# Ring places of the feed-forward weights, bias of the gate rows, and place of the last sample sums, in a one-layer decoder step

## What was changed

Three things are changed. First, all items from gu 0 on take the slot two further on, so gu 0 and gu 1 go where ada 14 and ada 15 were, and gu 2 and gu 3 where wo 0 and wo 1 were; the order of the queue stays. Second, the gates' biases are no longer loaded as four rows and added by a second TensorE product; they are loaded spread over 128 partitions into `gate_bc` itself (issued by ScalarE once the sample's query, which lies in the same place, has been read), and VectorE adds them with the 1. Third, TensorE forms the sample sums of the last gate-up chunk after step j = 3 of the down product, not after j = 1.

```diff
--- before.py
+++ after.py
@@ -69,6 +69,11 @@
           + [("ada", n) for n in range(ADA_EARLY, NADA - 2)] + [("wo", 0), ("wo", 1)] + [("ada", n) for n in range(NADA - 2, NADA)]
           + [("gu", n) for n in range(NGU)] + [("dn", n) for n in range(NDN)])
 PLACE = {item: n for n, item in enumerate(STREAM)}
+SLOT_OF, USES, LAST_IN = {}, {}, {}
+for _n, _item in enumerate(STREAM):
+    SLOT_OF[_item] = (_n + (2 if _n >= PLACE["gu", 0] else 0)) % RING
+    _before = [i for i in STREAM[:_n] if SLOT_OF[i] == SLOT_OF[_item]]
+    USES[_item], LAST_IN[_item] = len(_before), _before[-1] if _before else None
 
 
 SMALL = [("cs_all", (NT, ROPE)), ("cs_own", (ROPE,)), ("cs_s", (ROPE,)), ("causal", (RUN,)), ("halo_ok", (HALO,)),
@@ -174,7 +179,7 @@
 
         ident, ones = sb("ident", [P, P]), sb("ones", [P, P])
         sum32, head_sum = sb("sum32", [P, 32]), sb("head_sum", [P, H])
-        c_raw, cT, b_rows = sb("c_raw", [P, KD, 2]), sb("cT", [P, KD, 32]), sb("b_rows", [len(GATES), 512])
+        c_raw, cT = sb("c_raw", [P, KD, 2]), sb("cT", [P, KD, 32])
         b_cols, mod_tmp = sb("b_cols", [P, 6 * KD]), sb("mod_tmp", [P, 4, 2])
         ada_part, modT, gate_bc = sb("ada_part", [P, 2, 512]), sb("modT", [P, 6 * KD, 2]), sb("gate_bc", [P, 4, 512])
         u_own, mixT, mix_s = sb("u_own", [P, KD, TOWN]), sb("mixT", [P, KD, OWN]), sb("mix_s", [P, KD, 32])
@@ -263,16 +268,15 @@
             FREED["dn", n] = [(dn_sum, n + 1), (dns_used, n + 1)]
 
         def chunk(kind, n, *dims):
-            return of(ring[:, PLACE[kind, n] % RING], 0, *dims)
+            return of(ring[:, SLOT_OF[kind, n]], 0, *dims)
 
         def wait_chunk(eng, kind, n):
-            at = PLACE[kind, n]
-            eng.wait_ge(w_in[at % RING], 16 * (at // RING))
+            eng.wait_ge(w_in[SLOT_OF[kind, n]], 16 * USES[kind, n])
 
         w_early = [of(ring[:, k // 2], k % 2 * SLOT // 2, KD, 256) for k in range(ADA_EARLY)]
         w_ada = {n: chunk("ada", n, KD, 512) for n in range(ADA_EARLY, NADA)}
         w_cq = chunk("cq", 0, KD, QR)
-        uq_chunk = ring[:, PLACE["uq", 0] % RING]
+        uq_chunk = ring[:, SLOT_OF["uq", 0]]
         w_uq = of(uq_chunk, 0, KQ, H * (NOPE + ROPE))
         w_conv = [chunk("conv", n, KD, 512) for n in range(3)]
         w_o = [chunk("wo", n, KD, 512) for n in range(2)]
@@ -329,15 +333,14 @@
             @block.sync
             def _(sp):
                 def load(kind, n):
-                    at = PLACE[kind, n]
-                    for s, value in FREED[STREAM[at - RING]]:
+                    slot = SLOT_OF[kind, n]
+                    for s, value in FREED[LAST_IN[kind, n]]:
                         sp.wait_ge(s, value)
                     size = io["stream"][kind, n].shape[1]
-                    sp.dma_start(ring[:, at % RING, 0:size], io["stream"][kind, n]).then_inc(w_in[at % RING], 16)
+                    sp.dma_start(ring[:, slot, 0:size], io["stream"][kind, n]).then_inc(w_in[slot], 16)
 
                 sp.dma_start(c_raw[:], io["c_cols"]).then_inc(c_in, 16)
                 sp.dma_start(b_cols[:], io["b_cols"]).then_inc(c_in, 16)
-                sp.dma_start(b_rows[:], io["b_gates"]).then_inc(xn_in, 16)
                 for k in range(KD):
                     sp.dma_start(uT[:, k], io["x_cols"][:, k]).then_inc(x_in[k], 16)
                     sp.dma_start(w_early[k].rearrange("p k n -> p (k n)"), io["w_early"][k]).then_inc(x_in[k], 16)
@@ -515,6 +518,7 @@
                         act.wait_ge(sq_turned, 1)
                         act.activation(q_sT[:], ps[:, 7, 8:8 + KC], ACT.Copy)
                         act.activation(qr_sT[:], ps[0:ROPE, 7, 16:16 + H], ACT.Copy).then_inc(sqT_out, 1)
+                        act.dma_start(gate_flat, io["b_gates"][0].partition_broadcast(P)).then_inc(xn_in, 16)
                     for shift in SHIFT_AT.get(u, ()):
                         exponent(0, shift)
                 row_of_sums(12)
@@ -614,11 +618,7 @@
                 def gate_rows(n):
 
                     pe.wait_ge(mod_out, n + 1)
-                    pe.wait_ge(xn_in, 32)
-                    pe.matmul(ps[:, ada_bank(n), :], sum32[:, 0:1].to_broadcast([P, P]), ada_part[:, n % 2], start=True, stop=False)
-                    at = GATES[n]
-                    pe.matmul(ps[:, ada_bank(n), :], ident[0:len(GATES), at:at + 1].to_broadcast([len(GATES), P]), b_rows[:],
-                              start=False, stop=True).then_inc(bc_sum, 1)
+                    pe.matmul(ps[:, ada_bank(n), :], sum32[:, 0:1].to_broadcast([P, P]), ada_part[:, n % 2], start=True, stop=True).then_inc(bc_sum, 1)
 
                 def columns(n):
 
@@ -1064,6 +1064,7 @@
                         last.then_inc(dn_sum, 1)
                     if j == 1:
                         sample_sums(NGU - 2)
+                    if j == 3:
                         sample_sums(NGU - 1)
                 pe.wait_ge(hT_out, NGU)
                 for piece in range(len(DN_PIECES)):
@@ -1119,7 +1120,8 @@
                 def gate(n):
                     at = GATES[n]
                     dve.wait_ge(bc_sum, at + 1)
-                    ts(gate_bc[:, at], ps[:, ada_bank(n), :], 1.0, None, ALU.add).then_inc(bc_out, 1)
+                    dve.wait_ge(xn_in, 32)
+                    stt(gate_bc[:, at], ps[:, ada_bank(n), :], 1.0, gate_bc[:, at], ALU.add, ALU.add).then_inc(bc_out, 1)
 
 
                 for k in range(KD):
@@ -1515,7 +1517,7 @@
     b_cols = np.concatenate([np.ravel([(k, KD + k) for k in range(KD)]), np.ravel([[4 * b + m for m in range(4)] for b in LATE_BLOCK.values()])])
     common = {
         "b_cols": cols(a["b_ada"][0])[:, b_cols],
-        "b_gates": a["b_ada"].reshape(12, 512)[[LATE_BLOCK[n] for n in GATES]],
+        "b_gates": a["b_ada"].reshape(12, 512)[[LATE_BLOCK[n] for n in GATES]].reshape(1, -1),
         "w_early": blocks(a["w_ada"][0][:, early], 256),
         "w_ada": blocks(a["w_ada"][0], 512)[list(LATE_BLOCK.values())],
         "w_kv": by_rows(w_in[:, 3 * CONV + QR:]),
```

## What the kernel has to compute

```python
mod = (silu(c) @ w_ada + b_ada)[:, None, :]
sh_a, sc_a, g_a, sh_f, sc_f, g_f = split(mod, 6)
u = x * (1 + sc_a) + sh_a
# projections, short convolution, latent attention over u -> mix
a = mix @ w_o
x = layer_norm(ALPHA * x + (1 + g_a) * a, ln1_g, ln1_b)
u = x * (1 + sc_f) + sh_f
f = (silu(u @ w_gate) * (u @ w_up)) @ w_down       # D_FF = 2816
x = layer_norm(ALPHA * x + (1 + g_f) * f, ln2_g, ln2_b)
```

## Where the time went without the edit

| | us |
|---|---|
| median of 3 runs | 417.69 (417.14 to 418.41) |
| the profiled execution | 417.61 |
| its span on the slowest core (core 0) | 415.8 |
| spans of the eight cores | 410.1 to 415.8 |
| TensorE matmul busy on core 0 | 381.9 (92%) |
| VectorE busy | 207.4 (50%) |
| ScalarE busy | 73.9 (18%) |

### Profiler output for the unedited kernel

One profiled execution on the slowest core, in us unless ns is written; L12 is line 12 of the kernel. 1 busy time (PEld: TensorE's weight loads), 2 busy tenths in 40 slices (PEclk: granted clock), 3 DMA queues, 4 the chain that ended last, 5 costly groups with the idle time before them and its releaser, 6 DMA issues.

```text
span 415.8 us, 5574 instructions; the slowest of 8 cores (410.1 to 415.8 us)
## 1 busy us (share of the span) xinstructions
PE 381.9 (92%) x2250; PEld 235.3 (57%) x2250; DVE 207.4 (50%) x455; ACT 73.9 (18%) x168; POOL 26.5 (6%) x48
## 2 busy tenths in 40 slices
PE   7759999999999999998998995979999999989991
PEld 7526667889736355556665442534545455566671
DVE  1101126787513254326334005307886886789956
ACT  1112223322221141222232003122001001110000
POOL 1000000005000006411000002000000000000000
PEclk9889999999999998999999998889999999989997
DMA  6999998089999958659400003699996877888101
GB/s 159 312 309 329 335 336 305 27 273 317 338 328 342 340 184 304 220 148 292 169 2 2 0 2 123 208 301 334 298 340 218 287 253 266 273 254 316 69 0 52
DMA packets 11014, 93.19 MB, mean 224 GB/s; under 512 B 2151, under 2 KB 2792, under 8 KB 5228
## 3 DMA queue, kind: packets, MB, share of 16 engines
q1 hardware_dynamic: 8360, 80.60, 59.0%
q0 software_dynamic: 1472, 11.54, 8.6%
q10 hardware_dynamic: 1156, 0.70, 0.6%
HBM read 92.14 MB, written 0.69 MB: 223 GB/s over the span
## 4 chain that ended last, share of the span: by engine, by line
PE 74%; DMA 9%; DVE 7%; SPq 6%; ACT 1%; issue 1%; DVEq 0%
PE ps L1038 19%; PE ps L1052 8%; DMA ring<-in_w_early 7%; PE ps L694 6%; SPq L342 4%; PE ps L897 4%; PE ps L799 4%; PE ps L611 4%; PE ps L783 4%; PE ps L943 3%; PE ps L631 3%; DMA ring<-in_w_gu 2%; PE ps L1018 2%; PE ps L784 2%; PE ps L910 2%; PE ps L966 2%
## 5 line engine op out<-in xcount | busy, mean ns | idle before, releaser
L1038 PE MATMUL ps<-ring,arena_x 128*128 128x512 f32 x176 | 79.6, 606 | 2.6 <-DMA ring<-in_w_gu 2.6
L1144 DVE SCALAR_TENSOR_TENSOR arena_y<-ring,u_s,arena_y 128x512 f32<-128x512 f32 x77 | 57.9, 752 | 2.7
L1038 PEld LDWEIGHTS ps<-ring,arena_x 128*128 128x128 f32 x176 | 33.2, 194 | 40.5 <-issue 37.7
L1052 PE MATMUL ps<-ring,arena_y 128*128 128x256 f32 (+1 forms) x132 | 40.7, 467 | 0.0
L631 PE MATMUL ps<-arena_y,arena_x 128*128 128x288 f32 x128 | 36.4, 431 | 1.6 <-ACT arena_x L453 1.6
L1052 PEld LDWEIGHTS ps<-ring,arena_y 128*128 128x128 f32 x132 | 25.6, 197 | 13.3 <-issue 11.1
L611 PE MATMUL ps<-ring,cT 128*32 128x256 f32 (+1 forms) x256 | 26.1, 530 | 6.5 <-DMA ring<-in_w_early 6.4
L631 PEld LDWEIGHTS ps<-arena_y,arena_x 128*128 128x128 f32 x128 | 24.3, 199 | 10.8 <-issue 5.1
L1144 DVE SCALAR_TENSOR_TENSOR arena_x<-ring,h_s,arena_x 128x1024 f32<-128x1024 f32 x21 | 27.0, 1285 | 1.1
L1110 DVE TENSOR_REDUCE mod_tmp<-ps 128x4 f32<-128x16 f32 (+1 forms) x16 | 2.9, 183 | 48.7 <-PE ps L627 48.7
L694 PE MATMUL ps<-u_own,ring 128*128 128x145 f32 x192 | 24.6, 287 | 0.0
(11 more groups left out here) (310 smaller groups left out, 453.0 us busy)
## 6 DMA issues: line engine op xcount, KB each, us to landing
ring<-in_w_gu SPq DMA_DIRECT2D x11, 2048.0 KB, 10.1
ring<-in_w_ada SPq DMA_DIRECT2D x8, 2048.0 KB, 23.9
ring<-in_w_dn SPq DMA_DIRECT2D x5, 2048.0 KB, 9.4
ring<-in_w_early SPq DMA_DIRECT2D x8, 1024.0 KB, 27.2
ring<-in_w_conv SPq DMA_DIRECT2D x3, 2048.0 KB, 20.2
arena_x<-in_x_cols SPq DMA_DIRECT2D x8, 512.0 KB, 24.2
ring<-in_w_wo SPq DMA_DIRECT2D x2, 2048.0 KB, 11.0
ring<-in_w_cq SPq DMA_DIRECT2D x1, 1536.0 KB, 29.6
```

The source lines that it names most:

```text
L1038: last = pe.matmul(ps[:, WO_BANKS[n % 2], :], u2T[:, k], w_gu[n][:, k], start=k == 0, stop=k == KD - 1)
L1052: return pe.matmul(ps[:, bank, 0:cols.stop - cols.start], hT[:, j], w_dn[j // 4][:, j % 4, cols], start=j == 0, stop=j == KF - 1)
L1144: last = ts(acc, w, s, None, ALU.mult) if first and j == 0 else stt(acc, w, s, acc, ALU.mult, ALU.add)
```

## On the chip

New time over old: 0.9887, so faster.

| | before | after | |
|---|---|---|---|
| median us | 418.05 (4 runs) | 413.27 (4 runs) | ratio 0.9887, 95% interval 0.9853 to 0.9921 |
| again, on another chip | 417.98 | 413.41 | ratio 0.9905, 0.9877 to 0.9933 |
| profiled execution | 417.61 | 413.47 | |
| its span, slowest core | 415.8 (core 0) | 411.7 (core 3) | |

What follows compares the result with a forecast made beforehand. It took TensorE, busy 92% of the span, to bound the kernel where the change acts. The terms 4.2 + 0.4 + 2.6 + 1.7 - 0.8 gave 8.1 us, so 409.6 us, range 407.3 to 412.6.

Steps and rivals of the forecast that it cites:

- the ring places: Feed-forward start: chunk 0 issued earlier, so TensorE starts 2.6 us sooner and regains 1.7 us of slow matmuls; 4.3 us.
- the late sums: Down product: the removed 1.44 us wait becomes a later wait, counted 0, less 0.8 us for a slower clock behind it.
- The bias products: Attention's four gate chunks: each loses a 1.05 us bias product on TensorE, all of it won; 4.2 us.
- One load fewer at the head of the queue: Head of the load queue: one load's issue slot saved, about 0.4 us.

## Looking back

### Why the prediction was wrong

It forecast 409.6 us with a range up to 412.6, and 413.3 us were measured. The direction was right. The main cause of the gain is that TensorE no longer adds the gates' biases: that stretch alone is 5.5 us shorter on the median core. The main cause of the miss is two steps: the ring places, counted as 4.3 us on every core, gave 2.8 us at most, and the late sums, counted as a cost of 0.8 us, cost 2.8 us.

**The bias products, 4.2 us: right, a little small.** The prediction took 1.05 us of TensorE for each of four gate chunks. With only the biases changed, the stretch of the attention that holds the four chunks is 65.6 us on a core where it was 70.3 at the least, 4.7 us less. On the median core it is 5.5 us less, because a slower clock took 1.7 us more from four cores in the kernel before (granted 0.66 on core 0 from 157 to 162 us, 1.00 on core 3) and from two in the kernel after. The extra over 1.05 us lies in the transposes behind each product, 0.87 us of the chain instead of 1.03. This part alone brought the kernel from 417.14 to 413.10 us (ratio 0.9919, 0.9886 to 0.9952). In that stretch ScalarE's issue of the spread load and VectorE's wider addition cost nothing that a trace shows. Behind the last product, kernels with the spread load end 0.3 us later (8.7 us against 8.4), between the issue of the last store and the end of the span; why was not found out.

**One load fewer at the head of the queue, 0.4 us: not there.** The first product of the prompt's query projection (`w_cq`) starts after 66.7 us before and 66.8 us after (medians of eight cores), and single cores differ by 2 us from each other.

**The ring places, 4.3 us: 0.2 us alone, 2.1 us beside the bias part.** This is the first step that failed. The wait of 2.61 us for the feed-forward's first chunk was read on core 0, the slowest of the profiled run, and taken for all cores. Core 6 has 2.2 us of it and core 7 has 0.6; the other five had the chunk in time, because they were late themselves: between the sample's output projection and the transposes of the first LayerNorm they ran at half clock for much of the time, also in the filler products, which write a bank that nobody reads and are there to keep the clock up. Core 1 of the kernel before:

```profile
259.62 6.61 PE L991 MATMUL ps<-ring,mix_s 128*32 128x512 f32 x32 [0.26 <-DVE mix_s L1417]
...
268.76 4.11 PE L636 MATMUL ps<-ones,ident 128*128 128x128 f32 x20
...
273.94 0.67 PE L1038 MATMUL ps<-ring,arena_x 128*128 128x512 f32 x1 [0.20 <-ACT arena_x L572]
```

and its granted clock (third number from the end) in two windows:

```profile
262.00:266.00 4.00, 4.00 (x24) 0.79 (x16) 2.68 (x4) 0.60 (x1) 0.00 (x0) 0.55 0.46 115
268.00:272.00 4.00, 4.00 (x25) 4.00 (x25) 0.34 (x2) 0.00 (x0) 0.00 (x0) 0.63 1.04 401
```

Core 0 takes 4.93 and 2.48 us for the same two rows of projection and fillers. So core 1 loses in projection and filler products what core 0 loses in waiting, and an early chunk gives it nothing. Where the wait stood, the step was nearly right: the two cores that had it in full took 101.2 and 101.3 us from the sample's output projection to the first down product, and cores with fast fillers take 97.6 to 98.1 in the kernel after. With only the ring places changed, all eight cores were like core 1, that stretch was 100.5 us against 100.7, and the kernel's ratio 0.999 (0.9961 to 1.002). With only the biases changed, the fillers ran at full clock on seven cores of eight, and four of the eight then stood idle for 1.8 to 2.4 us ahead of the chunk; the median of the stretch was 100.1 us. With both, and the last sample sums at their old place, it was 98.0 us, and the kernel took 410.96 us (ratio 0.9838), 6.2 us less than the kernel before by the medians, against 4.0 us for the biases and 0.8 us, inside the noise, for the ring alone. That the two together give more than their sum is therefore shown by the stretches; in the times it is not clear of the noise.

Counted over seven profiles, the stage with the fillers was slow (12.5 us and more from the output projection to the transposes) on 20 of 24 cores of the three kernels with bias products and on 5 of 32 in the four profiles without them. Why an earlier stage decides this was not found out, and no run here tests it.

**The late sums, a cost of 0.8 us: 2.8 us.** This is the second step that failed, in one term of it. The prediction had the order of events right: the sums come two steps later, VectorE's down part starts later (1.8 us, where 2.2 were forecast), and TensorE no longer waits 1.44 us there but ahead of its last products (2.58 us, where some 1.4 were forecast). It also named a slower clock behind that wait, and sized it at 0.8 us. It is 3.4 us: the sums over partitions take 3.06 us instead of 1.84, the ten instructions behind them 4.61 instead of 2.40. The early wait had the same kind of slow stretch behind it, but only some 1.7 us of it (38.6 us from the first down product to the sums against 36.9 on the few cores that had none), and this is saved. So the longer wait costs 1.1 us, the slow clock behind it 3.4, and 1.7 are saved, which makes the 2.8. From the first down product to the last: 45.4 us before, 48.2 with the late sums, 44.9 with the late sums and the wait filled with idle products. The late sums alone made the kernel before 2.3 us slower (420.25 against 417.98 us, ratio 1.0055, 1.0028 to 1.0081). That the clock and not the wait is most of the cost is shown by the filled wait, where VectorE finished no earlier and 3.3 us came back, read on four cores.

The sum, on the median core: 5.5 + 2.8 - 2.8 - 0.3 = 5.2 us by stretches, where 8.1 were forecast; the medians of the eight spans differ by 5.0. The measured 4.8 us are of the slowest of eight cores, and the starts of the attention differ from core to core by some 3 to 5 us, more than is left over.

The Trainium skill, "TensorE: Matmul & The Clock Gate", section "HAM oscillation — how this bites in real kernels", tells of a kernel whose waits between bursts of products drop the clock to half, so that each next burst starts slow. The traces here agree for a wait of 2.58 us behind dense products, with granted clocks of 0.58 and 0.50 in the six microseconds behind it.

### What to carry to other kernels

A wait of the bounding engine costs its length plus the slow clock behind it, so look at what stands behind it: moving it from before 100 dense instructions to before the last 20 did not make it cheaper (1.44 us of wait and some 1.7 us of slow clock early, 2.58 us and 3.4 us late), and products that do nothing gave 3.3 us back. Read a wait on all cores before it is put into a sum: a wait that the slowest core has may be missing on others only because they are late for another reason, and then removing it gives nothing. A product of the bounding engine that another engine can take as an operand of an addition that it makes anyway was the safe gain here: 4.7 us for four of them, on every core.

### What the hardware showed beside that

The fillers meant to keep the clock up ran at half clock themselves on most cores of the kernels with bias products: twenty instructions in 4.11 us where other cores took 2.48, with a granted clock of 0.57 and no idle time in the window. They follow 1.95 us of products with a single column, but so do the fast ones, so these products alone don't bring it on. What does go with it is the clock before: on all 25 cores with slow fillers the sample's output projection, the stage ahead of those products, had taken 6.0 to 6.6 us, and on the 31 others 4.9 to 5.6 us. On core 0 of the kernel with only the ring places changed the granted clock was 0.50 from 257 to 264 us, in the projection, 1.00 from 266 to 268 and 0.53 from 268 to 270, in the fillers. What decides between the two courses was not tried.

On one chip, cores went to a granted clock of 0.81 some 15 us into the down product and stayed there. In the run with the sums put back, cores 0, 1, 6 and 7 had it and took 52.4 to 52.9 us from the first down product to the last, and cores 2 and 3, some 20 us behind the others, had it too, while cores 4 and 5 of the same execution stood at 1.00 and took 43.7 us. On another chip the same kernel took 45.4 on every core. The Trainium skill, "TensorE: Matmul & The Clock Gate", section "Seeing it yourself", names a peak-current limiter that takes a die to 13/16 of the clock (81.2%) while three or more of its cores run dense products. The 0.81 agrees with that figure, and on cores 0 to 3 the traces show the whole die; on the other die two cores had it and two did not. In the profiles from the other chips all eight cores ran as dense and no core had it: their mean granted clocks were 0.95 to 0.97. What brings it on was not tried.
